# Gate and up projections with the weights stationary and 256 tokens moving

**Profiler page.** The page is one execution under the profiler, slowest core; times in us unless marked ns, Lnnn a source line. Parts: engine busy times, 40 slices in busy tenths (PEclk is TensorE's granted clock), DMA queues, the critical chain, the costliest instruction groups (busy, mean ns, idle before and its releaser), DMA issues.

```text
span 411.5 us, 6232 instructions; the slowest of 8 cores (409.5 to 411.5 us)
## 1 busy us (share of the span) xinstructions
PE 396.1 (96%) x2243; PEld 337.0 (82%) x2243; DVE 276.9 (67%) x547; ACT 263.3 (64%) x525; POOL 0.4 (0%) x5
## 2 busy tenths in 40 slices
PE   2999999999999999999999999999999999999994
PEld 1788787798999999989688888888888888888883
DVE  2577956479888999989766685556557554554325
ACT  4598659799888898665566866363564644443304
POOL 0000000000000000000000000000000000000000
PEclk9999999999999999999999999999999999999999
DMA  7999930098856564116844886647464666696002
GB/s 194 312 310 298 335 114 0 2 226 257 233 153 209 161 220 134 53 52 199 262 114 141 209 251 204 207 153 203 154 211 149 192 217 204 179 282 198 6 2 102
DMA packets 21454, 73.05 MB, mean 178 GB/s; under 512 B 2384, under 2 KB 3120, under 8 KB 21424
## 3 DMA queue, kind: packets, MB, share of 16 engines
q1 hardware_dynamic: 21136, 72.26, 57.4%
q10 hardware_dynamic: 288, 0.39, 0.3%
HBM read 71.60 MB, written 1.05 MB: 177 GB/s over the span
## 4 chain that ended last, share of the span: by engine, by line
PE 83%; DMA 6%; DVE 5%; ACT 3%; issue 1%; SPq 1%; DVEq 0%; ACTq 0%
PE bank L1786 10%; PE bank L1785 10%; PE bank L1784 10%; PE bank L1843 5%; PE bank L1844 5%; PE bank L1845 5%; PE bank L1424 4%; PE bank L1441 3%; PE bank L1425 3%; PE bank L1395 3%; PE bank L1397 3%; PE bank L1396 3%; DMA raw<-w_in 3%; PE bank L1570 2%; PE bank L1571 2%; PE bank L1572 2%
## 5 line engine op out<-in xcount | busy, mean ns | idle before, releaser
L937 DVE SCALAR_TENSOR_TENSOR wl<-raw,gains,wh 128x512 fp32r<-128x512 f32 (+1 forms) x127 | 91.9, 780 | 30.4 <-ACT wh L547 30.3
L547 ACT ACTIVATE wh<-raw,gains 128x512 fp32r<-128x512 f32 (+1 forms) x127 | 85.3, 742 | 15.5 <-DMA raw<-w_gu 6.4
L1784 PE MATMUL bank<-wh,ht_hi 128*128 128x512 f32 x176 | 69.9, 397 | 0.0
L1786 PE MATMUL bank<-wl,ht_hi 128*128 128x512 f32 x176 | 69.5, 395 | 0.0
L1785 PE MATMUL bank<-wh,ht_lo 128*128 128x512 f32 x176 | 69.4, 395 | 0.0
L935 DVE TENSOR_TENSOR wl<-raw,wh 128x1024 fp32r<-128x1024 f32 x22 | 26.5, 1223 | 20.5 <-ACT wh L545 20.4
L1786 PEld LDWEIGHTS bank<-wl,ht_hi 128*128 128x128 f32 x176 | 33.2, 188 | 7.7
L1784 PEld LDWEIGHTS bank<-wh,ht_hi 128*128 128x128 f32 x176 | 33.2, 188 | 7.5
L1785 PEld LDWEIGHTS bank<-wh,ht_lo 128*128 128x128 f32 x176 | 33.2, 188 | 7.5
L1424 PE MATMUL bank<-wh,x_hi 128*128 128x512 f32 (+1 forms) x72 | 29.8, 416 | 8.1 <-ACT wh L547 8.0
L545 ACT ACTIVATE wh<-raw 128x1024 fp32r<-128x1024 f32 x22 | 22.8, 1058 | 23.2 <-PE bank L1845 14.6
(11 more groups left out here) (230 smaller groups left out, 777.8 us busy)
## 6 DMA issues: line engine op xcount, KB each, us to landing
raw<-w_gu SPq DMA_DIRECT2D x44, 512.0 KB, 5.5
raw<-w_down SPq DMA_DIRECT2D x22, 512.0 KB, 5.0
raw_f<-pre_feat SPq DMA_DIRECT2D x16, 512.0 KB, 7.0
raw_t<-pre_tok SPq DMA_DIRECT2D x16, 512.0 KB, 4.9
raw<-w_in SPq DMA_DIRECT2D x15, 512.0 KB, 8.3
raw<-w_out SPq DMA_DIRECT2D x8, 512.0 KB, 5.2
home<-w_in SPq DMA_DIRECT2D x4, 512.0 KB, 11.7
home<-w_kz SPq DMA_DIRECT2D x4, 272.0 KB, 9.2
```

The costliest lines, as they stand in the source:

```text
L547: e = act.activation(hi[:, o:o + w], src[:, o:o + w], ACT.Copy, scale=g)
L937: e = dve.scalar_tensor_tensor(out=lo[:, c], in0=src[:, c], scalar=g, in1=hi[:, c].bitcast(F32), op0=ALU.mult, op1=ALU.subtract)
L1784: pe.matmul(bank[:, 0:w], hi, w_hi, start=k == 0, stop=False)
L1786: e = pe.matmul(bank[:, 0:w], hi, w_lo, start=False, stop=k == KT - 1)
```

**Old kernel.**

| | before |
|---|---|
| median of 3 runs | 412.65 us |
| span of the profiled execution, slowest core | 411.5 us |
| spans of the 8 cores | 409.5 to 411.5 us |
| PE (TensorE matmul) busy | 396.1 us (96%), 2243 matmuls |
| PEld (TensorE weight load) busy | 337.0 us (82%), 2243 loads |
| DVE (VectorE) busy | 276.9 us (67%) |
| ACT (ScalarE) busy | 263.3 us (64%) |
| L1784, L1785, L1786: matmuls of gate and up | 176 each, 128 x 512 moving, 69.4 to 69.9 us busy each |
| L1797: turns of the activation | 44, 128 x 128 moving, 5.8 us busy |
| L1843, L1844, L1845: matmuls of the down projection | 84 each, 33.1 to 33.2 us busy each |
| first and last start of L1784 | 215.9 and 343.1 us |
| chain that ended last | PE 83%, DMA 6%, DVE 5%, ACT 3% of the span |

**Computes.**

```
h = h + jnp.concatenate([att, o_g], axis=-1) @ w_out[l]          # 1024 -> 1024

u = rms_norm(h, ffn_norm_g[l])
h = h + (jax.nn.silu(u @ w_ffn_gate[l]) * (u @ w_ffn_up[l])) @ w_ffn_down[l]   # 1024 -> 2816 -> 1024
return rms_norm(h[:, CHUNK:], final_norm_g)
```

**Patch.** The weights of gate and up become stationary, in blocks of 128 hidden columns, and all 256 own tokens move. The product comes out with the hidden units on its partitions, as the down projection wants it, and the turns of the activation are gone. The root of a token now belongs to a column: for the gate, the roots of all tokens are spread over the partitions once (`root_row`, turned by TensorE into `ROOTB`, copied to `root_cols`), and VectorE multiplies every gate product by them before `Silu`; for the up product the root is left out and multiplied in where the down projection is added to `h`. The first gate unit needs both token tiles, so the output projection goes by tile and half of the columns, and the residual and its turns by halves too. Two chunks now have banks of their own in turn.

```diff
+PAIRS = [w // (2 * P) for w in CHUNK_W]
...
+    gate_f, act_f = [[y[:, 512 * p:512 * p + 512] for p in range(2)] for y in y_all]
+
+    root_row = [m[:, 0:P] for m in mix]
+    root_cols = sbuf2("root_cols", [P, OWN])
...
+    def gate_banks(c):
+        return B[4 * (c % 2):4 * (c % 2) + 2]
+
+    def up_banks(c):
+        return B[4 * (c % 2) + 2:4 * (c % 2) + 4] if c < LAST else [B[4 * (c % 2) + 1]]
+
+    def both(ap):
+        return ap.rearrange("p (m q) -> p m q", m=2)
...
+        def turn_h(t, b):
+            act.wait_ge(ht_mm, 2 * t + b + 1)
+            act.activation(ht_hi[:, 4 * b:4 * b + 4, t * P:t * P + P],
+                           HTB[t][b][:, :].rearrange("p (k c) -> p k c", k=4), ACT.Copy).then_inc(ht_hi_ok, 1)
+
+        split(until=("G", 0, 1))
+        turn_h(0, 0)
+        turn_h(0, 1)
+        split(until=("G", 0, 2))
+        turn_h(1, 0)
         split(until=("G", 0, 3))
-        for t in range(TILES):
-            for b in range(2):
-                act.wait_ge(ht_mm, 2 * t + b + 1)
-                act.activation(ht_hi[:, 4 * b:4 * b + 4, t * P:t * P + P],
-                               HTB[t][b][:, :].rearrange("p (k c) -> p k c", k=4), ACT.Copy).then_inc(ht_hi_ok, 1)
+        turn_h(1, 1)
...
+        def act_hi(c):
+            for p in range(PAIRS[c]):
+                act.wait_ge(act_ok, 2 * c + p + 1)
+                k = BLOCK0[c] + 2 * p
+                act.activation(a_hi[:, k:k + 2, :], both(act_f[p]), ACT.Copy).then_inc(a_hi_ok, 1)
+
+        for c in range(len(CHUNK_W)):
             if c:
                 split_ahead(("G", c, 0))
-                act_turn(c - 1)
+                act_hi(c - 1)
             split_ahead(last_unit("G", c))
-            for t in range(TILES):
-                wait_product(act, g_mm, c, t, TILES - 1, last_unit("G", c))
-                act.wait_ge(h_newton, 3 * t + 3)
-                if c:
-                    act.wait_ge(act_ok, TILES * (c - 1) + t + 1)
-                act.activation(silu[t][:, 0:w], B[t][:, 0:w], ACT.Silu, scale=h_r[t]).then_inc(silu_ok, 1)
+            for p in range(PAIRS[c]):
+                act.wait_ge(gate_ok, 2 * c + p + 1)
+                act.activation(gate_f[p], gate_f[p], ACT.Silu).then_inc(silu_ok, 1)
...
-        def residual(t):
-
-            wait_product(dve, out_mm, 0, t, TILES - 1, ("OUT", KT - 1))
-            for half in range(2):
-                c = slice(512 * half, 512 * half + 512)
-                dve.tensor_tensor(h[t][:, c], OUTB[t][half][:, :], h[t][:, c], ALU.add).then_inc(h_ok, 1)
+        def residual(t, half):
+
+            wait_product(dve, out_mm, 0, 2 * t + half, 2 * TILES - 1, ("OUT", KT - 1))
+            c = slice(512 * half, 512 * half + 512)
+            dve.tensor_tensor(h[t][:, c], OUTB[t][half][:, :], h[t][:, c], ALU.add).then_inc(h_ok, 1)
 
         def h_root(i):
             dve.wait_ge(h_y_ok, i + 1)
             newton(h_ms[i], EPS, h_y[i], h_w[i], h_r[i], h_newton, 3 * i)
 
-        def turn_h(t):
-            for b in range(2):
-                dve.wait_ge(ht_hi_ok, 2 * t + b + 1)
-                dst = slice(4 * b, 4 * b + 4), slice(t * P, t * P + P)
-                dve.tensor_tensor(ht_lo[:, dst[0], dst[1]], HTB[t][b][:, :].rearrange("p (k c) -> p k c", k=4),
-                                  ht_hi[:, dst[0], dst[1]].bitcast(F32), ALU.subtract).then_inc(ht_lo_ok, 1)
+        def turn_h(t, b):
+            dve.wait_ge(ht_hi_ok, 2 * t + b + 1)
+            dst = slice(4 * b, 4 * b + 4), slice(t * P, t * P + P)
+            dve.tensor_tensor(ht_lo[:, dst[0], dst[1]], HTB[t][b][:, :].rearrange("p (k c) -> p k c", k=4),
+                              ht_hi[:, dst[0], dst[1]].bitcast(F32), ALU.subtract).then_inc(ht_lo_ok, 1)
 
         dve.wait_ge(x_own_in, 16 * TILES)
-        residual(0)
-        split(2)
-        turn_h(0)
+        residual(0, 0)
         split()
-        residual(1)
+        residual(0, 1)
         split()
-        turn_h(1)
+        turn_h(0, 0)
+        turn_h(0, 1)
+        residual(1, 0)
+        split()
+        turn_h(1, 0)
+        residual(1, 1)
+        split()
+        turn_h(1, 1)
         for t in range(TILES):
             h_root(t)
-
-        def act_turn(c):
-            nb = CHUNK_W[c] // P
-            for t in range(TILES):
-                dve.wait_ge(a_hi_ok, TILES * c + t + 1)
-                k, cc = slice(BLOCK0[c], BLOCK0[c] + nb), slice(t * P, t * P + P)
-                dve.tensor_tensor(a_lo[:, k, cc], B[4 + t][:, 0:nb * P].rearrange("p (k c) -> p k c", k=nb),
-                                  a_hi[:, k, cc].bitcast(F32), ALU.subtract).then_inc(a_lo_ok, 1)
-
-        for c, w in enumerate(CHUNK_W):
+            dve.wait_ge(h_newton, 3 * t + 3)
+            dve.tensor_scalar(root_row[t], ident, 0.0, h_r[t], ALU.mult, ALU.add).then_inc(root_row_ok, 1)
+
+        def act_lo(c):
+            for p in range(PAIRS[c]):
+                dve.wait_ge(a_hi_ok, 2 * c + p + 1)
+                k = BLOCK0[c] + 2 * p
+                dve.tensor_tensor(a_lo[:, k:k + 2, :], both(act_f[p]), a_hi[:, k:k + 2, :].bitcast(F32),
+                                  ALU.subtract).then_inc(a_lo_ok, 1)
+
+        for c in range(len(CHUNK_W)):
             if c:
                 split_ahead(("G", c, 0))
-                act_turn(c - 1)
-            split_ahead(last_unit("U" if c < LAST else "G", c))
-            for t in range(TILES):
-                dve.wait_ge(silu_ok, TILES * c + t + 1)
+                act_lo(c - 1)
+            split_ahead(last_unit("G", c))
+            if c == 0:
+                dve.wait_ge(root_mm, TILES)
+                dve.tensor_copy(root_cols[:, :], ROOTB[:, 0:OWN]).then_inc(root_ok, 1)
+                dve.wait_ge(root_ok, 1)
+            for p in range(PAIRS[c]):
                 if c < LAST:
-                    wait_product(dve, u_mm, c, t, TILES - 1, last_unit("U", c))
-                if c:
-                    dve.wait_ge(act_mm, TILES * (c - 1) + t + 1)
-                up = B[2 + t][:, 0:w] if c < LAST else B[t][:, w:2 * w]
-                dve.scalar_tensor_tensor(out=act_f[t][:, 0:w], in0=up, scalar=h_r[t], in1=silu[t][:, 0:w],
-                                         op0=ALU.mult, op1=ALU.mult).then_inc(act_ok, 1)
+                    wait_product(dve, g_mm, c, p, 1, last_unit("G", c))
+                else:
+                    dve.wait_ge(g_mm, c + 1)
+                dve.tensor_tensor(both(gate_f[p]), both(gate_banks(c)[p][:, :]),
+                                  root_cols[:, :].unsqueeze(1).broadcast_to([P, 2, OWN]), ALU.mult).then_inc(gate_ok, 1)
+            if c < LAST:
+                split_ahead(last_unit("U", c))
+            for p in range(PAIRS[c]):
+                dve.wait_ge(silu_ok, 2 * c + p + 1)
+                if c < LAST:
+                    wait_product(dve, u_mm, c, p, 1, last_unit("U", c))
+                else:
+                    dve.wait_ge(w_used, RING_INDEX[last_unit("G", c)] + 1)
+                dve.tensor_tensor(act_f[p], up_banks(c)[p][:, :], gate_f[p], ALU.mult).then_inc(act_ok, 1)
         split_ahead(("DOWN", 0))
-        act_turn(len(CHUNK_W) - 1)
+        act_lo(LAST)
         split(until=("DOWN", HT - 1))
         dve.wait_ge(g_final_in, 16)
-        dve.wait_ge(act_mm, TILES * len(CHUNK_W))
         c = slice(512, 1024)
         dve.wait_ge(w_used, RING_INDEX["DOWN", HT - DOWN_TILE_MAJOR - 1] + 1)
-        dve.tensor_tensor(h[1][:, c], DOWNB[1][1][:, :], h[1][:, c], ALU.add).then_inc(y_early, 1)
+        dve.scalar_tensor_tensor(out=h[1][:, c], in0=DOWNB[1][1][:, :], scalar=h_r[1], in1=h[1][:, c], op0=ALU.mult,
+                                 op1=ALU.add).then_inc(y_early, 1)
...
+    ROOTB = B[6]
...
+        def out_half(k, t, half):
+            w_hi, w_lo = unit_weights(("OUT", k), 512 * half, 512)
+            hi, lo = mt_hi[:, k, t * P:t * P + P], mt_lo[:, k, t * P:t * P + P]
+            out = OUTB[t][half][:, :]
+            pe.matmul(out, hi, w_hi, start=False, stop=False)
+            pe.matmul(out, lo, w_hi, start=False, stop=False)
+            return pe.matmul(out, hi, w_lo, start=False, stop=k == KT - 1)
 
         for t in range(TILES):
             pe.wait_ge(mt_lo_ok, TILES + t + 1)
-            for k in range(4, KT):
-                if k == 6:
-                    if t == 0:
-                        turn_gla(1)
-                    else:
-                        turn_h(0)
-                if t == 0:
-                    ready(("OUT", k))
-                e = out_unit(k, t)
-                if t == TILES - 1:
-                    e.then_inc(w_used, 1)
-            if t < TILES - 1:
-                e.then_inc(out_mm, 1)
-
-
-        def ffn_unit(name, bank, t):
+            for half in range(2):
+                for k in range(4, KT):
+                    if k == 6 and t == TILES - 1:
+                        if half == 0:
+                            turn_h(0, 0)
+                            turn_h(0, 1)
+                        else:
```

(166 more changed lines are left out.)

**Forecast.** TensorE was taken to bound gate and up: 1.6 us more for matmuls, 4.8 less for removed turns and 0.2 back for root turns make 3.0 us less; with 0.3 us of wait, 409.9 us was predicted, range 408.8 to 411.6.

**Outcome.** Run time stayed within half a per cent, down by 0.43%.

The changed kernel takes 411.15 us (median of 6 runs), the kernel before 412.88 us in the same runs. The ratio is 0.9957, with a 95% interval of 0.9944 to 0.9971: 1.8 us less, between 1.2 and 2.3 us. One run of the changed kernel (428.32 us) was disturbed and is left out of the ratio; its other five lie between 410.54 and 411.81 us.

A forecast was written before the change was run, and what follows sets the result against it.

The forecast's parts named there:

- What bounds gate and up: Gate and up, 245 to 285 us: TensorE busy all 40.00 us at clock 1.00, VectorE 23.57, ScalarE 22.24 us.
- The turns taken out: Gate and up: 44 turns of the activation removed from TensorE, 0.109 us each, 4.8 us less.
- Two turns for the roots: TensorE turns added for the roots of the tokens, putting back 0.2 us.
- Twice as many matmuls of half the width: Gate and up: 1,056 matmuls at 0.1175 us, 124.1 us, against 528 at 0.232 us, 122.5 us; 1.6 us more.
- The waits: Gate and up: alternating banks spare TensorE waits for VectorE; first gate unit waits 0.3 us for both token tiles.
- The way to the other side: Gate and up: weight loads set 0.1235 us a matmul, 7.9 us more, end at 416.0 us; slower had chance 0.06.

**Why the prediction was right in direction and too large in size.**

The time was forecast at 409.9 us, between 408.8 and 411.6; it came out at 411.15 us. The direction and the bound were right, the gain was 1.8 us (1.2 to 2.3) where 2.7 were forecast. The gain comes from the turns of the activation that are gone from TensorE, 4.8 us, less 2.7 us that twice as many matmuls of half the width cost.

**What bounds gate and up.** Said: TensorE alone, with room left on the other engines. Right: after the change it is busy 40.00 of 40.00 us there at a granted clock of 1.00, VectorE 24.58 and ScalarE 20.87 us, and but for its first matmul and the turns the starts of TensorE's matmuls show no wait.

**The turns taken out.** Said: 44 turns of the activation at 0.109 us, 4.8 us, all on the path. Right, and this is the main cause of the gain. With 40 turns put back into free banks, read by nobody, gate and up grew from 126.1 us to between 130.4 and 130.7 us, 0.11 us a turn, and the kernel took 416.5 us. Two turns for the roots were forecast at 0.2 us; in the trace the gate matmul ahead of them and the second behind them start 0.46 us apart where 0.24 is usual, so the size holds.

**Twice as many matmuls of half the width: the step that was mis-sized.** Said: 1,056 matmuls at 0.1175 us, read from one group of an older stage with the same shape (L1570 to L1572, in the linear attention), 1.6 us more than 528 at 0.232 us. Measured: 0.1187 us, 2.7 us more (1,056 x 0.1187 = 125.4 against 528 x 0.2323 = 122.7). With the matmuls of gate and up in the kernel before cut to 256 columns and nothing else changed, gate and up took 130.9 us in place of 128.0 and the kernel 416.4 us, 3.8 us more (2.6 to 5.1). So more than half of what the turns had cost goes back into the number of matmuls. That the forecast came as near as it did is in part luck: the group that was read is one of the three slower among twelve such groups of 24 on that core. The other nine start about 0.1135 us apart, and at that pace the same sum would have given 405.7 us.

A matmul costs 0.1187 us with 256 columns and 0.2323 with 512. A straight line through the two has a part of about 5 ns that doesn't depend on the width; it gives 0.1258 us for 272 columns, and such matmuls of the kernel before start 0.1257 us apart. The groups at 0.1135 us don't lie on it, so the 5 ns are an estimate for this stage and no constant. Other orders of the matmuls (loops exchanged, operands exchanged, one moving operand for all) kept 126.0 to 126.1 us for the stage, so neither how often the region written changes nor the repeated moving operand has a part in it. A rival that no run took away is the weight loads, one to each matmul, which now fill the whole stage. That 272 columns take 7 ns longer than 256, with one load each, speaks against the loads alone setting the pace.

The Trainium skill, "TensorE: Matmul & The Clock Gate", section "Back-to-back issue gap", gives the warm gap of an isolated matmul with N columns as N / 2.4 + 2.5 ns, and so a fixed part of each. By that rule, as an estimate, the two shapes would be 109.2 and 215.8 ns apart and the extra 1.3 us. The trace agrees that two narrow matmuls cost more than one wide one, but has 118.7 and 232.3 ns, and these decide.

**The waits.** Said: with banks that alternate by chunk TensorE has nothing to wait for, and the first gate unit waits 0.3 us. Right: 0.25 us, for the low part of the first half of the second token tile. What was not counted: the output projection by halves wants its weight units sooner, and a late low part of one costs 0.14 us in all. From the first turn of the linear attention's output for the second token tile to the first gate matmul the typical core takes 0.8 us more, 0.44 of it turns that merely moved there. That the halves are needed in the changed kernel was shown by letting its output projection go by whole token tiles again: the kernel took 414.7 us, slower than before, with 2.2 us more idle time of TensorE, and on five of eight cores the lower clock for some 3.3 us behind it.

**The end.** Not in the sum: the token's root is now multiplied in where the down projection is added to the stream. That VectorE instruction takes 0.48 us for 128x256 in place of 0.42, and the time from the last matmul's start to the end went from 5.9 to 6.0 us on the slowest core, and from 6.0 to 6.1 us on the median core.

**The way to the other side.** Said, with a chance of 0.06 for a slower kernel: with loads at short widths the stage could run at 0.1235 us a matmul, 7.9 us more, and the kernel end at 416.0 us. Loads do fill the whole stage now (40.00 of 40.00 us), but the pace stayed at 0.1187 us. The stretch that gave 0.1235 us also held matmuls with 272 columns, which start 0.126 us apart.

**Where the measured 1.8 us lie.** Turns of the activation -4.8, root turns +0.2, number of matmuls +2.7, waits around the first gate unit about +0.4, end +0.1: 1.4 us less, within the interval of 1.2 to 2.3. In the two profiled executions the stages from the first turn of the linear attention's output for the second tile on give -1.5 us by the medians of the cores and -1.7 us on the slowest ones. The spans of these executions differ by 2.7 us, but 1.0 us of that arose ahead of the change, where the opening wait for the first weights was 8.0 us in one and 6.3 us in the other. The change leaves the work ahead of that turn as it was, and the kernel before with halved matmuls, which has the same work there, got to it at 199.3 us on its median core, against 200.6 us for the kernel before. So this 1.0 us is counted as spread and as no part of the effect.

**What to carry to other kernels.**

- Turning a product over so that its output has the layout that the next one reads saves the turns, and where TensorE is the bound they are worth just their own time (0.11 us each here). Price the new form by distances between starts, not by durations, and over every group of a stage with that shape, not one: the groups of one older stage ran at 0.1135 or 0.1178 us, the new stage at 0.1187, and the narrower moving side cost 2.7 of the 4.8 us.
- A product that moves all tokens needs all of them ready. Give the stage ahead of it an order in which the last part to be ready is small, or the wait eats the gain, and the clock may fall behind it.
- Before a difference of two spans is taken for the effect, take off what lies ahead of the change: here 1.0 of 2.7 us.

**What the runs showed of the hardware.**

Streams of matmuls with 256 moving columns at full clock kept one of a few paces here. The linear attention's stage of the kernel before has two of them on its slowest core. A stretch of 20 matmuls from a quick group, on its timeline:

```profile
111.27 0.28 PE L1570 MATMUL bank<-kd_hi,x_hi 128*128 128x256 f32 x1
...
113.54 0.28 PE L1572 MATMUL bank<-kd_hi,x_lo 128*128 128x256 f32 x1
```

This takes 2.27 us, 0.1135 each; 20 matmuls of the group at 118.35 us, with operands of the same names, take 2.35 us. Nine of the twelve groups of 24 run at the quicker pace. Gate and up ran at 0.1187 us in the changed kernel and in every variant, and in single chunks of two variants at 0.1200. In the older stage the transfers' share of the DMA engines' time doesn't decide it: quick groups stand beside shares of 0.00 and of 0.95, slow ones beside 0.02 and 0.47. What picks the pace wasn't found, and nothing tried here brought gate and up to the quick one, which by 1,056 x (0.1187 - 0.1135) would be worth an estimated 5.5 us.

With the output projection by whole token tiles, the granted clock fell to 0.51 for 3.33 us after TensorE had been busy for only 0.88 of 3.17 us. These are the numbers of the slowest core, where a full stream had been running again for 0.91 us when it fell. It fell on five cores of eight, with the same program on all. The Trainium skill, "TensorE: Matmul & The Clock Gate", section "What's actually happening", describes a clock with two states, 1.2 and 2.4 GHz, set by how busy TensorE was. The 0.51 of that stretch and starts 0.21 us apart agree with the lower one.
